# Prompt blocks attended and scored with direct projections, and the preparation of fused sub-key weights moved into the sample's projections

## The diff under test

- The prompt's two blocks no longer use fused attention weights: keys and values are projected once (`a_job`), and each block gets its queries, logits, weighted values and output projection (`queries`, `logits`, `weigh`, `project`). w_q and w_xo are loaded whole.
- The prompt's blocks are scored with w_pq and the sub-keys one after the other (`query`, `match`), with w_pq streamed anew for each block. The fused sub-key weights are made in the sample's projections instead, four `w_job` behind each of the first eight projections, and go to `wp_d` in 16 stores issued by ScalarE.
- The taps of the prompt's convolution (31 for each of four chunks) are put at the places where VectorE waits in the recurrence (`fill`), the rest behind it.
- The prompt's second block is mixed in four pieces between the steps of the first block's attention, and its attention runs between the first block's routing steps.
- The sample's rows are normalized and turned beside the prompt's routing, and the order and number of the dots between those steps differ. The ring of weight buffers has six slots for the prompt and three for the sample (four and two before).

The core of the diff:

```diff
--- before.py
+++ after.py
@@ -50,9 +50,18 @@
 B_JOBS = [(kind, i, q) for kind, i in B_ITEMS for q in range(PER_ITEM[kind])]
...
+A_JOBS = [("k", i, 0) for i in range(4)] + [("v", i, half) for i in range(4) for half in range(2)]
 W_ITEMS = 8
 W_JOBS = [(i, q) for i in range(W_ITEMS) for q in range(4)]
-ITEMS = (Z_ITEMS + len(B_ITEMS) + W_ITEMS, Z_ITEMS + len(B_ITEMS))
+ITEM_AT = [("z", i) for i in range(Z_ITEMS)] + B_ITEMS + [(kind, i) for kind in ("w", "pq") for i in range(W_ITEMS)]
+
+
+FEED = ([("z", i) for i in range(Z_ITEMS)] + [(kind, i) for kind in "kv" for i in range(4)]
+        + [("pq", n) for n in range(2 * W_ITEMS)],
+        [("z", 0), ("z", 1), ("w", 0), ("w", 1), ("z", 2), ("w", 2), ("w", 3), ("z", 3), ("w", 4), ("w", 5), ("z", 4),
+         ("w", 6), ("w", 7), ("z", 5), ("z", 6), ("z", 7)] + B_ITEMS)
+FED_SLOT = ([j % 4 for j in range(16)] + [(0, 1, 4, 5)[n % 4] for n in range(2 * W_ITEMS)],
+            [2 if kind == "w" else i % 2 for kind, i in FEED[1][:16]] + [n % 2 for n in range(len(B_ITEMS))])
...
@@ -513,45 +525,57 @@
             load_gates(m0)
             load_item(m0, 2)
             load_item(m0, 3)
-            for j in range(4, Z_ITEMS + 4):
-                load_item(m0, j)
+            load_item(m0, 4)
+            load_item(m0, 5)
             for k in range(KD):
                 load_wo(m0, k)
...
+            load_item(m0, 7)
+            load_item(m0, 8)
+            load_item(m0, 9)
+            sp.dma_start(qk, a["w_q"].rearrange("(k p) n -> p k n", p=P)).then_inc(qk_load, 16)
+            load_item(m0, 10)
+            load_item(m0, 11)
+            sp.wait_ge(m0.tr_done, len(m0.xs))
+            sp.dma_start(vo, a["w_xo"].rearrange("(k p) n -> p k n", p=P)).then_inc(vo_load, 16)
+            for b in range(2):
+                load_again(m0, b)
+            for j in range(12, 18):
+                load_item(m0, j)
+            sp.wait_ge(m0.b_took, len(A_JOBS))
             for half in range(2):
                 sp.dma_start(subk[half], a["subk"][half]).then_inc(s_subk, 16)
-            for j in range(Z_ITEMS + 4, Z_ITEMS + 8):
...
-            for j in range(Z_ITEMS + 8, ITEMS[0]):
-                load_item(m0, j)
-            store_x2(0)
-            sp.wait_ge(w_took, len(W_JOBS))
-            sp.dma_start(wp_d[:, :, 0:D], wp[0]).then_inc(wp_store, 16)
-            sp.dma_start(wp_d[:, :, D:2 * D], wp[1]).then_inc(wp_store, 16)
...
+            store_x2(0)
+            for j in range(20, 26):
+                load_item(m0, j)
             store_x2(1)
-            for i in range(3, m1.nb + MB):
+            load_item(m0, 26)
+            load_item(m0, 27)
+            load_x(m1, 3)
+            load_item(m0, 28)
+            load_x(m1, 4)
+            load_item(m0, 29)
+            load_x(m1, 5)
+            load_item(m0, 30)
+            load_item(m0, 31)
+            for j in range(3):
+                load_item(m1, j)
+            load_gates(m1)
+            for i in range(6, m1.nb + MB):
                 load_x(m1, i)
...
             def take_w(n):
 
                 i, q = W_JOBS[n]
+                part = n // 2
+                s = part % 3
                 act.wait_ge(w_done, n + 1)
-                dst = wp[i // 4][:, 2 * q:2 * q + 2, (i % 4) * 256:(i % 4 + 1) * 256]
-                act.activation(dst, m0.b_bank(n).rearrange("p (j n) -> p j n", j=2), ACT.Copy).then_inc(w_took, 1)
+                if part >= 3 and n % 2 == 0:
+                    act.wait_ge(wp_store[s], 16 * (part // 3))
+                dst = w_stage[s][:, n % 2 * BANK:(n % 2 + 1) * BANK]
+                act.activation(dst, w_bank(n), ACT.Copy).then_inc(w_took, 1)
+                if n % 2:
+                    act.wait_ge(w_took, n + 1)
+                    to = wp_d[:, 2 * q - 2:2 * q + 2, (i // 4) * D + i % 4 * 2 * P:(i // 4) * D + (i % 4 + 1) * 2 * P]
+                    act.dma_start(to, w_stage[s].rearrange("p (k n) -> p k n", k=4)).then_inc(wp_store[s], 16)
 
             def center_squares(i):
                 act.wait_ge(cen_ready, i + 1)
...
@@ -1015,43 +1079,59 @@
             act.wait_ge(m0.pads_ready, CH)
             for n in range(len(JOBS)):
                 take_job(m0, n)
-            mixer_tail(m0)
+            prompt_tail(m0)
             norm1(0)
-            for n in range(W_SPLIT[0]):
-                take_w(n)
+            keep_queries(0)
             softmax(0)
-            for n in range(W_SPLIT[0], W_SPLIT[1]):
-                take_w(n)
             keep_probs(0)
+            keep_values(0)
             norm2(0)
-            for n in range(W_SPLIT[1], len(W_JOBS)):
-                take_w(n)
+            norm1(1)
+            take_query(0, 0)
             keep_h(0)
-            norm1(1)
+            take_query(0, 1)
+            for i in range(3):
+                squares(m1, i)
+            take_query(0, 2)
+            keep_queries(1)
+            take_query(0, 3)
             softmax(1)
             keep_probs(1)
+            keep_values(1)
...
 
@@ -1578,62 +1663,124 @@
                 cand_top(2 * q)
                 experts(b, q)
 
-            mixer(m0, no_tick)
...
+            summed = [0] * CH
+
+            def prompt_taps(chunks, n):
+
+                for _ in range(n):
+                    open_chunks = [c for c in range(chunks) if filled[c] < TAPS31]
+                    if not open_chunks:
+                        return
+                    c = min(open_chunks, key=lambda c: summed[c])
+                    if filled[c]:
+                        v.wait_ge(dve_own, summed[c])
+                    else:
+                        v.wait_ge(m0.dve_took, c + 1)
+                    ins = tap(m0, c, filled[c], 0, m0.T)
+                    filled[c] += 1
+                    if filled[c] == TAPS31:
+                        ins.then_inc(conv_ready, 1)
+                    else:
+                        ins.then_inc(dve_own, 1)
+                        own[0] += 1
+                        summed[c] = own[0]
+
+            def fill():
+
+                prompt_taps(glued[0], 2)
+
+            glued = [0]
+
+            def mixer0(m):
+
+                conv4(m, 0, no_tick)
+                conv4(m, 1, no_tick)
+                for c in range(CH):
+                    lru(m, c, 0, fill)
+                    glu(m, c, no_tick)
+                    glued[0] = c + 1
+                    lru(m, c, 1, fill)
+                    if c + 2 < CH:
+                        conv4(m, c + 2, no_tick)
+                prompt_taps(CH, CH * TAPS31)
+
+            def choose_with(b, q, n):
+
+                top16(b, q)
+                dots_to(picked[0] + n)
+                cand_top(2 * q)
+                dots_to(picked[0] + n)
+                experts(b, q)
+                dots_to(picked[0] + n)
+
+            def pad_conv():
+
+                v.wait_ge(w_done, len(W_JOBS))
+                for c in range(CH):
+                    v.memset(m1.CI[c][:, 0:A31], 0.0)
+                    ins = v.memset(m1.CI[c][:, A31 + m1.T:], 0.0)
+                link(ins)
+
+            mixer0(m0)
             center(0)
             scale(0)
             glue(0)
             roots(0)
             mix_out(m0, 0, no_tick)
             norm1(0)
-            mix_out(m0, 1, no_tick)
+            mix_unit(m0, 1, 0, 0)
             h1(0)
             row_max(0)
+            mix_unit(m0, 1, 0, 1)
             probs(0)
+            mix_unit(m0, 1, 1, 0)
             add_attention(0)
             norm2(0)
+            mix_unit(m0, 1, 1, 1)
             h2(0)
             norm1(1)
             choose(0, 0)
...
+            choose_with(0, 1, 3)
+            for i in range(3):
+                recip_rstd(m1, i)
+            choose_with(0, 2, 3)
             row_max(1)
-            dots_to(2)
+            dots_to(20)
             probs(1)
-            dots_to(4)
-            choose(0, 2)
-            dots_to(6)
+            dots_to(22)
+            choose_with(0, 3, 3)
+            gate_in(0)
...
-            choose(0, 3)
-            gate_in(0)
-            v.wait_ge(s_done, 2 * Q)
-            v.wait_ge(wp_store, 32)
-            for c in range(CH):
-                v.memset(m1.XP[c][:, 0:A4], 0.0)
-                v.memset(m1.XP[c][:, A4 + m1.T:A4 + m1.T + 1], 0.0).then_inc(m1.pads_ready, 1)
             keep_index(0)
-            for i in range(m1.nb + MB):
...
+            recip_rstd(m1, 4)
+            choose_with(1, 0, 4)
+            for q in range(1, Q):
+                if q == 3:
+                    v.wait_ge(s_done, 2 * Q)
+                    for c in range(CH):
+                        v.memset(m1.XP[c][:, 0:A4], 0.0)
+                        v.memset(m1.XP[c][:, A4 + m1.T:A4 + m1.T + 1], 0.0).then_inc(m1.pads_ready, 1)
                 top16(1, q)
-                dots_to(39 + 12 * q + 4)
+                dots_to(picked[0] + 4)
+                if q < 3:
...
@@ -1821,11 +1969,31 @@
                                            start=True, stop=True)
```

(267 more changed lines are left out.)

330 lines of the change are left out of this document (165 added, 165 removed).

## The program it belongs to

```python
def mem_cross_attn(x, mem, g_xattn, g_mem, w_xq, w_xkv, w_xo):
    h = rmsnorm(x, g_xattn)
    m = rmsnorm(mem, g_mem)                                   # 256 x 1024
    q = (h @ w_xq).reshape(B, S, N_XHEADS, XHEAD_DIM)         # 4 heads of 256
    k, v = jnp.split(m @ w_xkv, 2, axis=-1)
    ...
    s = jnp.einsum('bshd,bmhd->bhsm', q, k) * (1.0 / math.sqrt(XHEAD_DIM))
    p = jax.nn.softmax(s, axis=-1)
    o = jnp.einsum('bhsm,bmhd->bshd', p, v).reshape(B, S, D_MODEL)
    return o @ w_xo

def peer(x, g_peer, w_pq, sub_keys, u_tab, v_tab):            # tables of 16384 x 1024
    h = rmsnorm(x, g_peer).reshape(T, D)
    q = (h @ w_pq).reshape(T, N_PEER_HEADS, 2, D_SUBKEY)      # 8 heads, 2 halves of 128
    s = jnp.einsum('thpk,hpnk->thpn', q, sub_keys)            # 128 sub-keys for each half
    ...                                                       # top 16 of the 256 pairs of two top 16s
    # per token 128 expert rows of u and 128 of v:
    act = jax.nn.gelu(jnp.einsum('td,tkd->tk', xb, ub)) * g
    return jnp.einsum('tk,tkd->td', act, vb)

def encode(x, mem, params):
    x = x + mixer(...)    # W_in, RG-LRU in both directions, a gated convolution of 31 taps, W_out
    x = x + mem_cross_attn(...)
    x = x + peer(...)
    return rmsnorm(x, g_final)
```

## The kernel as it stood

| | |
|---|---|
| time, median of 3 | 4229.27 us (4224.05 to 4232.81) |
| profiled execution, its own time | 4228.06 us |
| its span in the trace | 4225.6 us |
| mean granted clock of TensorE, share of full speed | 0.755 |
| PE busy, matmuls | 2445.7 us (58%) |
| DVE busy | 2655.0 us (63%) |
| POOL busy | 2507.6 us (59%) |
| ACT busy | 584.2 us (14%) |
| moved by DMA | 1500.15 MB, of which indirect gathers 1342.34 MB |

### Its profile

One profiled execution on the slowest core, in us unless ns is written; L12 is line 12 of the kernel. 1 busy time (PEld: TensorE's weight loads), 2 busy tenths in 40 slices (PEclk: granted clock), 3 DMA queues, 4 the chain that ended last, 5 costly groups with the idle time before them and its releaser, 6 DMA issues.

```text
span 4225.6 us, 30994 instructions
## 1 busy us (share of the span) xinstructions
PE 2445.7 (58%) x9556; PEld 988.2 (23%) x9556; DVE 2655.0 (63%) x6022; ACT 584.2 (14%) x1197; POOL 2507.6 (59%) x2585
## 2 busy tenths in 40 slices
PE   8998686977743776355355455345445445433345
PEld 6754332354211332021011011011112111100001
DVE  3516697775688854858757756856955955955420
ACT  6222403422101310010000000010010000000000
POOL 0001456743435654677777777777777777777775
PEclk9998797979876797677576578667667767765667
DMA  5325678988977998899999999999999999999998
GB/s 184 136 78 200 235 245 300 370 318 331 362 276 259 361 349 328 337 420 419 419 420 419 417 420 416 412 419 417 412 418 418 409 419 419 412 407 420 420 420 362
DMA packets 408484, 1500.15 MB, mean 355 GB/s; under 512 B 44800, under 2 KB 49280, under 8 KB 400768
## 3 DMA queue, kind: packets, MB, share of 16 engines
q0 software_dynamic: 368640, 1342.34, 80.0%
q1 hardware_dynamic: 33024, 147.45, 9.2%
q10 hardware_dynamic: 6656, 8.39, 0.5%
HBM read 1467.07 MB, written 30.93 MB: 355 GB/s over the span
## 4 chain that ended last, share of the span: by engine, by line
POOL 28%; DMA 22%; DVE 18%; PE 16%; issue 12%; ACT 2%; DVEq 1%; POOLq 0%; ACTq 0%; SPq 0%
POOL arena L671 16%; POOL arena L653 12%; DMA arena<-in_u,IDX 12%; DMA arena<-in_v,IDXT 8%; DVE arena L1347 7%; PE ps L1975 3%; PE ps L2010 3%; PE ps L1958 2%; PE ps L1837 2%; PE ps L1815 2%; DVE arena L1239 2%; DMA vo_scratch<-arena 1%; PE ps L1844 1%; DVE arena L1414 1%; DVE arena L1411 1%
## 5 line engine op out<-in xcount | busy, mean ns | idle before, releaser
L653 POOL DMA_INDIRECT arena<-in_u,IDX x1280 | 1272.2, 994 | 1135.5 <-DVE arena L1347 464.3
L1347 DVE SCALAR_TENSOR_TENSOR arena<-arena,ps 128x1024 f32<-128x1024 f32 x1152 | 1382.0, 1218 | 804.5 <-DMA arena<-in_u,IDX 793.4
L1975 PE MATMUL ps<-arena,ZB 128*32 128x512 f32 x5120 | 976.8, 903 | 1394.7 <-DMA arena<-in_v,IDXT 1379.2
L671 POOL DMA_INDIRECT arena<-in_v,IDXT x1280 | 1233.0, 963 | 557.5 <-issue 377.3
L1975 PEld LDWEIGHTS ps<-arena,ZB 128*32 128x32 f32 x5120 | 194.3, 142 | 2078.2 <-issue 2073.8
L2010 PE MATMUL ps<-arena 128*128 128x512 f32 x1216 | 556.7, 613 | 3.5 <-ACT arena L934 2.2
L987 ACT ACTIVATE ZB<-ACTT 128x4 f32<-128x4 f32 x320 | 62.9, 207 | 2002.1 <-PE ps L1975 1998.8
L2010 PEld LDWEIGHTS ps<-arena 128*128 128x128 f32 x1216 | 234.5, 198 | 346.8 <-issue 340.7
L1815 PE MATMUL ps<-arena 128*128 128x512 f32 (+1 forms) x768 | 285.7, 532 | 8.3 <-ACT arena L765 6.1
L1239 DVE SCALAR_TENSOR_TENSOR arena<-arena,cols 128x256 f32<-128x256 f32 (+3 forms) x480 | 244.5, 546 | 5.1
L1815 PEld LDWEIGHTS ps<-arena 128*128 128x128 f32 x768 | 147.3, 194 | 147.1 <-issue 138.1
(11 more groups left out here) (184 smaller groups left out, 1936.8 us busy)
## 6 DMA issues: line engine op xcount, KB each, us to landing
arena<-in_items SPq DMA_DIRECT2D x56, 1024.0 KB, 5.9
arena<-in_u,IDX POOLq DMA_INDIRECT x1280, 11.9
arena<-in_v,IDXT POOLq DMA_INDIRECT x1280, 10.1
arena<-in_w_out SPq DMA_DIRECT2D x20, 512.0 KB, 7.5
arena<-x_scratch SPq DMA_DIRECT2D x17, 512.0 KB, 6.5
wp_scratch<-arena SPq DMA_DIRECT2D x2, 4096.0 KB, 18.1
arena<-wp_scratch SPq DMA_DIRECT2D x16, 512.0 KB, 7.3
arena<-wp_scratch SPq DMA_DIRECT2D x2, 4096.0 KB, 31.2
```

The source lines that it names most:

```text
L653: g.indirect_dma_start(out=u_slot[U_SLOT[n]], out_offset=None, in_=a["u"], in_offset=bass.IndirectOffsetOnAxis(ap=IDX[b % 2][:, k:k + 1], ...
L671: g.indirect_dma_start(out=v_slot[V_SLOT[group] * GROUP + quad], out_offset=None, in_=a["v"], in_offset=bass.IndirectOffsetOnAxis(ap=IDXT[ ...
L1347: v.scalar_tensor_tensor(out=u, in0=u, scalar=1.0, in1=h_at(b), op0=ALU.mult, op1=ALU.mult, accum_out=DOT[b % 2][:, k:k + 1])\
L1975: ins = t.matmul(ACC[32 * quad:32 * quad + 32, half * BANK:(half + 1) * BANK], ZB[:, z + quad * ZW:z + quad * ZW + 32], v_slot[V_SLOT[n] * ...
```

## Measured

The edit cost 0.81% of the run time.

The changed kernel takes 4260.04 us (median; 4255.92 to 4261.37) against 4224.05 us before (4215.98 to 4232.81): ratio 1.0081, 95% interval 1.0064 to 1.0098. It is slower by 0.8%, where I had forecast 2.2% less. The profiled execution's span is 4258.2 us.

The account below looks back on a forecast made before the run. DMA engines, full from about 1,800 us with gathers, were taken to bound the end, which moves with the stretches ahead. Stage 70 to 120 us earlier, loads costing up to 38: 4229 less about 95, forecast 4135 us, range 4065 to 4190.

Parts of the forecast that it names:

- That the DMA engines are full at the end, and the end moves with the front: From about 1,800 us DMA engines are full, about 420 GB/s, gathering expert rows; the end moves as much as stretches ahead shrink.
- First gather near 270 us: Prompt's part: mixing starts near 160 us, then about 110 us to the first gather, which leaves 85 us earlier than 355.7.
- The sample's projections 80 to 100 us earlier, as their rows are turned beside routing: Sample's projections on TensorE, begun at 496.6 us before, would begin perhaps 80 to 100 us earlier.
- VectorE reaches the sample's mixer over 100 us earlier: VectorE gets to the sample's mixer over 100 us earlier, so the stage behind moves by 70 to 120 us.
- The sub-key jobs give back 30 us: Sub-key matmuls among the sample's projections cost 30 us of the earlier start: 256 records at 7.5 us for 64.
- 16 MB more to load, up to 38 us: Extra loads of 16 MB cost up to 38 us where DMA engines are full, little where they are not.
- The strongest way to the other side: Sample's front, paced by VectorE's dots and given more work, ends no earlier; extra 16 MB make 4255 us; slower at 0.06.

## Looking back

### Why the prediction was wrong

**The measured cause.** The change made the prompt's part faster and the sample's recurrence start later: at 690.5 instead of 664.7 us. These 25.8 us are most of the 32.6 by which the span grew; the other 7 came behind it, on 3560 us. The start is late because TensorE's program ahead of it begins no earlier and is longer. The sample's projections begin at 505.05 us instead of 496.61. The sub-key jobs, the matmuls that make the fused sub-key weights, now stand among the first eight of them and take 8 x 3.79 = 30.3 us. The transpose of the second prompt block's index, which VectorE needs before it can go on to the sample's mixer, stands behind them all and behind one projection more than before, 13.9 us. Before, TensorE came to this transpose early and stood 19.5 us for VectorE, so that much was free. Together this is 33 us, and the transpose came 32.8 us later (647.8 against 615.0): VectorE, done with routing at 540.7 us, waited 107.5 us for it. With the transpose ahead of the third projection the kernel took 4238.75 us (21.3 less than 4260.04), with the sample's rows normalized and turned earlier 4217.4 (42.6 less), with both 4196.61 (63.4 less, and 28.1 less than the kernel before). No run took the sub-key jobs out; doubling them, with the early transpose, cost 25.6 us for 28.2 us of added matmuls.

**That the DMA engines are full at the end, and the end moves with the front: right.** "Front" has to be read as the sample's stage, though, not the first gather. The length from the sample's first scores to the end moved by 3 us at most over six kernels whose spans differ by 71 us.

**First gather near 270 us: right, in part by luck.** It left at 275.5 us instead of 355.7. Mixing began at 173.75 us and not near 160, and from there it took 101.7 us and not 110; the two errors partly cancel. And the early gather was taken for a gain in itself, and it is none unless the sample's stage follows. At 550 us the changed kernel had issued 89 gathers of `u` against 63 before; but from 541 to 648 us VectorE stood, its dots freed no buffers, and 3 gathers left in 107 us. By 700 us it had 117 against 132.

**The sample's projections 80 to 100 us earlier, as their rows are turned beside routing: the step that failed.** They began 8 us later. The turning did move beside the routing, but each row block needs a reciprocal from VectorE, and those stand in VectorE's program between routing steps and dots, the last five some 10 us apart (489.39 and 499.42 us the last two). I had read "beside" as "free" and had not followed the last row block through the program that paces it. With the last five reciprocals moved into one routing step, and with the convolution's pads zeroed earlier and other PSUM banks for the sub-key jobs so that the projections could follow, these began at 463.4 us, 41.7 us earlier, and the kernel came out 42.6 us faster: one for one. Even so that is 33 us before the old start, not 80 to 100, and even with both edits the kernel came out 28.1 us under the kernel before and not 95; what would bring the rest was not tried.

**VectorE reaches the sample's mixer over 100 us earlier: wrong.** It finished routing 79 us earlier (540.7 against 619.7) and then waited 107.5 us for the transpose, which let it into the mixer 28.5 us later than before (648.16 against 619.67). The diff showed the transpose's new wait, for all 32 sub-key jobs (it stands behind eight projections, and stood behind seven); I priced the jobs as 30 us of TensorE and not as something that the index queues behind. It is VectorE's longest wait in this stage, but not the largest part of the loss: taking it away gave 21.3 us, as VectorE then waited 73.0 us for the first gates (the gate products that the recurrence starts from), which TensorE reached at 664.55 us all the same.

**The sub-key jobs give back 30 us: right in size.** They took 30.3 us, and with the transpose out of the way doubling them cost 25.6 us. But they were set against a start 80 to 100 us earlier, which did not come.

**16 MB more to load, up to 38 us: no sign of it.** The traffic grew from 1500.15 to 1517.02 MB, but the stretch from the sample's first scores to the end, in which the DMA engines fill up, was only 2.8 us longer than before. What the loads cost ahead of it was not measured by itself.

**The strongest way to the other side: close in time by luck.** I gave the case that the sample's front starts earlier but ends no earlier 4255 us, close to the 4260 measured, and put it at 0.06. That is not what happened: the sample's projections did not start earlier at all, and the extra 16 MB, which were to make the 4255, left no sign. Of the dots, loads, stores and products that I named as what would hold the front, the products did, beside two places in the programs' order; the dots had a part in so far as the reciprocals stood among them and the routing steps, which no run separates. VectorE's and TensorE's programs, followed from the prompt's last routing step to the sample's first gate, were the place to look.

### What to carry to other kernels

Moving work "beside" another stage puts it into some engine's program, and it then moves at that program's pace: follow the last piece of the moved work, not the first, through the engine that releases it. When a stage ends earlier, look at once for what its next instruction waits on; a short operation placed for the old schedule (here one transpose) can stand behind work newly added to another engine. And a wait's length in the profile is not its price: taking away 107.5 us of waiting here gave 21.3 us, since the next wait, 73.0 us for gates that come out of the same TensorE program by way of ScalarE, took its place.
